# Two of the samples' row gathers, ahead of or behind the barrier after the compression

### What does this kernel compute?

```python
def nsa_sample(q, gate, cmp_new, slc_new, win_new, cache_cmp, cache_slc, win_buf, page_table, comp_w, rel_bias):
    ...
    def gather_past(cache):
        return cache[page_table].reshape(bsz, past_len, 2, KV_HEADS, HEAD_DIM)

    cmp_all = jnp.concatenate([gather_past(cache_cmp), cmp_new], axis=1)
    slc_all = jnp.concatenate([gather_past(cache_slc), slc_new], axis=1)
    ...
    kc, vc, cend = compress_kv(cmp_all, comp_w)
    ks_blk, vs_blk = selection_blocks(slc_all)
    o = nsa_attend(q, qpos, kc, vc, cend, ks_blk, vs_blk,
                   win_all[:, :, 0], win_all[:, :, 1], wpos, gate, rel_bias)
```

### What was edited?

The issues of the gathers of samples 2 and 3 move from the end of the compression's GpSimd stream to the start of the sample attention's, ahead of that of sample 5, and their wait for the compression's last large product goes.

```diff
@@ -1021,9 +1021,6 @@
             pool.wait_ge(regrouped_k, 8)
             pool.wait_ge(regrouped_v, 8)
             gather_past(k, pool, 4)
-            pool.wait_ge(pre_done, 18)
-            gather_past(k, pool, 2)
-            gather_past(k, pool, 3)
 
         @block.sync
         def _(sp):
@@ -1311,7 +1308,8 @@
 
         @block.gpsimd
         def _(pool):
-            gather_past(k, pool, 5)
+            for b in (2, 3, 5):
+                gather_past(k, pool, b)
             for b in (6, 7):
                 pool.wait_ge(pv_done, 1)
                 gather_past(k, pool, b)
```

### What does the profiler show before the change?

How to read it: one execution, slowest core, us unless ns; L and a number is a source line. 1 busy time by engine, 2 the same in 40 slices (tenths; PEclk the granted TensorE clock), 3 DMA queues, 4 the chain that set the end, 5 groups by cost and what they waited for, 6 DMA issues and landing times. The chain is left out here.

```text
span 2099.7 us, 35248 instructions
## 1 busy us (share of the span) xinstructions
PE 1980.8 (94%) x14428; PEld 1891.3 (90%) x14428; DVE 831.7 (40%) x1562; ACT 650.0 (31%) x1166; POOL 797.9 (38%) x639
## 2 busy tenths in 40 slices
PE   7999999966799998999989899999999999999999
PEld 6999989954578888999989889999999999999798
DVE  4103534323777875112241259333333430322633
ACT  5121044422577674001011233323232310201423
POOL 2223300000445554333333316777677733332130
PEclk9999989968899999999999899999999999999899
DMA  6233464343400002111113131222332232422112
GB/s 246 62 91 121 93 233 162 120 162 133 145 2 2 2 2 82 46 46 46 46 36 132 31 121 51 71 90 86 115 105 76 86 118 75 136 79 71 41 41 82
DMA packets 168157, 182.62 MB, mean 87 GB/s; under 512 B 21177, under 2 KB 151811, under 8 KB 165155
## 3 DMA queue, kind: packets, MB, share of 16 engines
q1 hardware_dynamic: 162034, 131.48, 20.1%
q0 software_dynamic: 2304, 33.56, 4.1%
q10 hardware_dynamic: 3696, 15.86, 2.0%
HBM read 148.12 MB, written 36.94 MB: 88 GB/s over the span
## 5 line engine op out<-in xcount | busy, mean ns | idle before, releaser
L607 POOL CAST WS<-W 128x1024 fp32r<-128x1024 f32 (+1 forms) x87 | 96.6, 1110 | 548.3 <-PE proj_acc L599 147.5
L2533 PE MATMUL banks<-ZR,WR 128*128 128x258 f32 x1976 | 294.5, 283 | 0.6 <-POOL WR L2454 0.6
L2533 PEld LDWEIGHTS banks<-ZR,WR 128*128 128x128 f32 x1976 | 262.5, 190 | 0.8 <-POOL WR L2454 0.8
L609 POOL TENSOR_TENSOR WS<-W,WS 128x1024 fp32r<-128x1024 f32 (+1 forms) x87 | 216.2, 2485 | 7.0
L2454 POOL TENSOR_TENSOR WR<-WQ,WR 128x512 fp32r<-128x512 f32 x114 | 172.3, 1518 | 99.2 <-ACT WR L2686 99.2
L2533 PE MATMUL banks<-HH,WR 128*128 128x258 f32 x1216 | 203.1, 284 | 2.3 <-issue 2.3
L2812 DVE TENSOR_TENSOR E<-E,banks 128x516 f32<-128x516 f32 x133 | 92.0, 692 | 237.6 <-PE banks L2533 234.7
L599 PE MATMUL proj_acc<-HH,WS 128*128 128x344 f32 x912 | 174.4, 324 | 5.3 <-DVE HL L531 5.3
L2533 PEld LDWEIGHTS banks<-HH,WR 128*128 128x128 f32 x1216 | 171.0, 191 | 2.5 <-issue 2.5
L599 PEld LDWEIGHTS proj_acc<-HH,WS 128*128 128x128 f32 x912 | 149.2, 190 | 6.1 <-issue 4.2
L599 PE MATMUL merge_acc<-HH,WS 128*128 128x344 f32 x768 | 146.6, 323 | 7.4 <-DVE HL L531 7.4
(11 more groups left out here) (506 smaller groups left out, 4151.2 us busy)
## 6 DMA issues: line engine op xcount, KB each, us to landing
W<-in_w_in SPq DMA_DIRECT2D x30, 512.0 KB, 3.9
gated_values<-E ACTq DMA_DIRECT2D x22, 516.0 KB, 2.9
WQ<-in_w_ffn_up SPq DMA_DIRECT2D x38, 256.0 KB, 2.9
WQ<-in_w_ffn_gate SPq DMA_DIRECT2D x38, 256.0 KB, 3.2
W<-in_w_ffn_down SPq DMA_DIRECT2D x16, 384.0 KB, 3.1
W<-in_w_ffn_down SPq DMA_DIRECT2D x16, 320.0 KB, 3.1
kept_x<-Z SPq DMA_DIRECT2D x1, 4128.0 KB, 13.3
Z<-kept_x SPq DMA_DIRECT2D x1, 4128.0 KB, 13.5
```

What stands on the lines that cost most here:

```text
L607: k.nc.gpsimd.tensor_copy(k.WS[:, ws, 0, 0:nk, :], w).then_inc(hi_done, 1)
L609: k.nc.gpsimd.tensor_tensor(k.WS[:, ws, 1, 0:nk, :], w, k.WS[:, ws, 0, 0:nk, :].bitcast(F32), ALU.subtract).then_inc(split_done, 1)
L2533: last = nc.tensor.matmul(acc[:, b + h, 0:QN], k.WR[:, RING[j], part, c, :], src[:, c, h * QN:(h + 1) * QN], start=(c == 0 and part == 0 a ...
```

### How long did it take before?

| what | value |
|---|---|
| median of 3 runs | 2101.72 us (2097.79 to 2102.58) |
| span of the profiled execution | 2099.7 us |
| TensorE busy | 1980.8 us (94%) |
| VectorE busy | 831.7 us (40%) |
| GpSimd busy | 797.9 us (38%) |
| ScalarE busy | 650.0 us (31%) |
| software DMA queue, the gathers | 33.56 MB in 2304 packets |
| issue of one of the eight gathers on GpSimd | 0.93 to 0.94 us |

### Did it help?

Change in run time: -0.56%.

The median fell from 2101.72 to 2089.31 us (five runs each); the ratio is 0.9944, with a 95% interval of 0.9932 to 0.9956. The profiled execution spans 2087.5 us (2099.7 before), with the same 35248 instructions. TensorE is as busy as it was (1981.4 us against 1980.8), so the kernel does the same work with less standing still.

A forecast was written before the change was run, and what follows sets the result against it. The prediction held that no engine bounds the kernel where the change acts: it stands still at the barrier. Sum: 2101.7 - 11.5 (gap) + 1 (later gathers) - 1.5 (clock) = 2089.7 us; predicted 2089.5, range 2083 to 2095.

The forecast's parts named there:

- the prediction's first step: At the compression's end: no engine bounds; GpSimd's drain, 421.3 to 434.9 us, waits for two gathers the barrier does not need.
- One small step: At the barrier behind the compression: the fifth rows' gather, issued at 397 us, has landed, so the drain finds nothing outstanding.
- The strongest way to a slower kernel: At the barrier: drain not waiting for these gathers stays, their 4.2 MB partly exposed, some 4 us: 2106 us; slower 0.03.
- The later start of the gathers: In the sample attention: both gathers start 4 us later; the fourth rows might cost 0 to 2 us, taken as 1.
- the sum for all traffic: In the sample attention: 8.4 MB at 438 GB/s take 19 us, from 425.5 to about 445.
- The clock term: TensorE around the gap: 3 us instead of 14 may keep its clock higher, giving back 0 to 3 us, taken as 1.5.
- all later work only shifts: Behind the barrier: apart from the gather and clock terms, later work moves earlier with its length unchanged.
- the large term, the gap: Between compression and sample attention: the sample attention starts at about 424.5 instead of 436.0 us, 11.5 us earlier.
- the two small terms: In the sample attention: 1 us lost to later gathers, 1.5 us regained by TensorE's higher clock.

### Why was the prediction right?

**The kernel stood still because GpSimd's drain waited for two gathers that nobody needed yet.** This was the prediction's first step and is the main cause of the measured outcome. The five engines meet at a barrier behind the compression; TensorE was there at 422.9 us, but GpSimd's drain lasted 13.6 us, to 434.9, because the second of two gathers issued just ahead of the barrier landed at 434.3. With both gathers behind the barrier the gap, from the compression's last operation to the sample attention's first, shrank from 12.81 to 1.30 us: 11.5 us, where the median fell by 12.4. The prediction had 11.5. Three more kernels support the cause: with only one gather left ahead, the gap was 8.2 us; with three ahead, 18.6 us; and with 4.2 MB of plain loads issued by SyncE in their place, in flight across the barrier, 1.3 us. In every trace GpSimd's drain ended 0.5 to 0.6 us after the landing of the last gather it had issued, while SyncE's drain took 0.12 us with its 4.2 MB under way. Whether that is the engine or the kind of transfer is not shown, as no kernel had a plain load issued by GpSimd. The Trainium skill, PSUM — Partial Sum Buffer, section Engine vs sequencer instructions, says that "drain waits for the engine to go fully idle"; the traces agree for GpSimd, if the gathers that it issued count as its work.

**One small step missed, at no cost.** With the two gathers gone from ahead of the barrier, the prediction had the drain find nothing outstanding. It still found the gather of sample 4, issued at 399.1 us, and lasted 8.6 us; but it ended at 407.5, and TensorE worked until 424.8.

**The strongest way to a slower kernel did not come.** It was that the drain waits for something else and stays, with 4.2 MB added to the new stage: 2106 us. The drain no longer held anyone once the two gathers were gone from ahead of it.

**The later start of the gathers cost nothing, where 1 us was allowed.** The prediction had the keys of samples 2 and 3 wanted at 439.5 and 443.8 us, 15.0 and 19.3 us into the stage, and all 8.4 MB of the gathers of samples 2, 3 and 5 and of four window loads landed by 445. In the trace of the changed kernel the stage began 1.9 us later than in that sum, the keys were wanted at 441.4 and 445.0, and the rows had landed by then, at 437.5 and 443.7. The three gathers landed 6.2 us apart in the order of their issue, so that the one of sample 5, wanted last, came last: at 449.9 us, 5 us later than the sum for all traffic had it, with no one waiting. The margin of sample 3 was 1.3 us. In the kernel with idle transposes in the gap, where TensorE came to these keys earlier, at 443.0 us, it was used up, and TensorE stood idle for 0.7 us until the rows had landed.

**The clock term had about the right size, and its mechanism did not come.** A gap of 3 us instead of 14 was to keep TensorE's clock up, for 1.5 us. It did not: the clock fell to 1.2 GHz in both kernels, 2 to 3 us after TensorE stopped. It came back about 18 us into the stage instead of 23, and the stage took 99.5 us instead of 101.7. Up to the issue of the gather of sample 6 that is worth 0.7 us (46.4 us from the stage's start instead of 47.1); another 1.2 us come from the last gather, which landed 15.8 us after its issue instead of 17.0. The prediction's "all later work only shifts" left this out. That the shorter gap is the reason is not shown, and the other kernels speak against it: with gaps of 8.2 and 18.6 us the clock came back earlier still and the stage took 97.5 and 97.2 us, and a gap partly filled with idle transposes left the time unchanged (2089.5 us).

So the large term, the gap, was right by its mechanism, while the closeness of the sum, 2089.7 us against 2089.31 measured, is in part luck: the two small terms were to give 0.5 us together, and the traces show 2.2 us in that stage and none for waits. The traces of the two kernels differ by 12.2 us and not by 14.1 only because the one of before ran 1.9 us ahead when the compression ended, ahead of anything that was changed. Differences of this size also lie within what executions of one kernel show: five of the kernel before took 2097.8 to 2104.0 us.

### What carries over to other kernels?

A gather issued by GpSimd just ahead of a barrier is no prefetch: GpSimd's drain at the barrier waits until it has landed, and all engines wait with it. Issue it first thing behind the barrier, or so early that it has landed before the slowest engine arrives, or, where the addresses are fixed, let SyncE issue a plain load. Before moving it, set its landing, with the traffic that it will share the queues with, against the moment at which its data are first wanted; the gathers landed in the order of their issue here, so issue them in the order of use.

### What did the runs show of the hardware that was not expected?

- GpSimd's drain took 13.6, 9.0 and 17.9 us with two, one and three gathers of 2.1 MB outstanding, SyncE's 0.12 us with two plain loads of 2.1 MB outstanding.
- The same sample attention took 97.2 to 101.8 us in six traces. The higher the mean granted clock of its first 24 us (0.51 to 0.77), the earlier its first four samples were done (47.1 to 43.5 us from its start), and this clock did not follow the length of the idle time ahead of the stage. A difference of 2 to 4 us between two kernels with such a stage says little on its own; the gap, read from the trace, says it directly.
- Three gathers of 2.1 MB issued 1.2 us apart, beside four loads of 0.5 MB, landed 10.4, 15.4 and 20.3 us after their issue; the gathers that ran alone took 7.9 to 8.3 us. The Trainium skill, DMA: Bandwidth & Descriptors, section Anatomy of one DMA — SWDGE (gpsimd) path, fits such a transfer as 2.0 us plus its bytes at 436 GB/s, which is an estimate of 6.8 us for 2.1 MB; the measured 7.9 to 8.3 us are longer, and they decide.
